# Three norms of a fp32 decoder step: sums in two parts, modulation products inside the waits, recurrent half of the output projection first

## The edit

For norms 2, 4 and 5 the squares of the last pair of blocks are no longer added to `sumsq` on VectorE; TensorE accumulates `sumsq` (all earlier pairs) and `part2` (the last pair) into one PSUM result, with up to four modulation products around the second part. The steps S_XBC and S_FF2 now take four products each, in that place; the steps before S_XBC lose four, the first two of S_FF2 had two each. Gains are made earlier, the samples' scaling is reordered, and low piece 3 is made in the norm after block 6. In the first step of the output projection the recurrent half is taken for both column pairs (pieces 0 to 3) before the SSD half (4 to 7), and all eight recurrent blocks are split ahead of norm 3. The order of `pieces_ahead` is not touched.

```diff
-                           (S_FF2, (2,) * 8), ...
+        GAP_STEPS = (S_XBC, S_FF2)
+        per_step = {S_XBC: 4, S_FF2: 4}
+        ... (2 * UPS + DNS, (2,) * 6), (S_FF2 + 2, (2,) * 6), ...
...
+            if step_of[a] in GAP_STEPS:
+                at = step_of[a] - (2 if a % 4 < 2 else 1)
...
+            t, half, group = what, j // 2, j % 2
+            if kind == "out" and t == 0:
+                half, group = group, half
...
+        def full_place(s, m):
+            return (m // 2 % 2, 8 * (m // 4) + 4 * (m % 2)) if s == S_OUT else (m // 4, 4 * (m % 4))
...
             def norm(n, shift, a0, h0, s, inserts):
+                ch.link(TT(samp[:, :, :], x[:, :, NT:COLS], gain[:, :, 1:9], ALU.mult))
                 dve.wait_ge(std_ready, n)
                 ch.link(dve.reciprocal(rstd[:, :], rstd[:, :]))
-                norm_samples()
-                TT(samp[:, :, :], samp[:, :, :], mods[:, shift, :, 1:9], ALU.add).then_inc(aff_ready, 1)
...
+                aff(0)
+                ch.link(TT(samp[:, :, :], samp[:, :, :], rstd[:, NT:COLS].unsqueeze(1).to_broadcast([P, KD, NB]), ALU.mult))
+                TT(samp[:, :, :], samp[:, :, :], mods[:, shift, :, 1:9], ALU.add).then_inc(aff_ready, 1)
+                aff(1)
+                lo(0)
+                dve.wait_ge(hhi_ready, a0 + 2)
+                TT(h_lo[:, :, NT:COLS], samp[:, :, :], h_hi[:, :, NT:COLS].bitcast(F32),
+                   ALU.subtract).then_inc(h_ready, 1)
+                for k in range(2, KD):
+                    aff(k)
+                    lo(k - 1).then_inc(h_ready, 1)
                     if k in inserts:
                         lo_piece(s, inserts[k], "full")
...
-                if squares:
+                if ends:
+                    TT(part2[:, :, :], xs, xs, ALU.mult).then_inc(sumsq_ready, 1)
+                elif squares:
...
                 if kind == "z" and u == 7:
-                    for k in range(4):
+                    for k in range(KW):
                         out_l_lo(k)
...
-                    mark = ch.add(dve.reciprocal(rstd[:, :], rstd[:, :]))
-                    for k in range(4, KW):
-                        out_l_lo(k)
-                    ch.wait(mark)
+                    ch.link(dve.reciprocal(rstd[:, :], rstd[:, :]))
...
-                    dve.memset(part2[:, 0, 0:1], 0.0).then_inc(sumsq_ready, 1)
                     lo_piece(S_FF2, 2, "full")
-                    lo_piece(S_FF2, 3, "full")
-                    make_gain(SC3, "g_ffn2")
-                    norm(4, SH3, N2 + KD, 3 * KD, S_FF2, {})
+                    norm(4, SH3, N2 + KD, 3 * KD, S_FF2, {6: 3})
...
+            def sums_and_products(n, step):
+                gap = products_at.get(step, ())
+                MM(b6[:, 0:COLS], ones[:, :], sumsq[:, 0, :], start=True, stop=False)
+                MM(b6[:, 0:COLS], ones[:, :], sumsq[:, 1, :], start=False, stop=False)
+                for a in gap[:1]:
+                    ada_product(a)
+                pe.wait_ge(sumsq_ready, n)
+                MM(b6[:, 0:COLS], ones[:, :], part2[:, 0, :], start=False, stop=False)
+                MM(b6[:, 0:COLS], ones[:, :], part2[:, 1, :], start=False, stop=True).then_inc(sumsq_spread, 1)
+                for a in gap[1:]:
+                    ada_product(a)
...
-                                if kind == "out" and what == 0 and m == 1:
+                                if s == S_OUT and m == 2:
                                     pe.wait_ge(y_placed, 16)
                                     sumsq_total(3)
```

More of the change, by code:

```diff
@@ L198, in build @@
         ada_sum = outcol[:, 0:512]
+        gap_sum = silu_g.rearrange("p a n -> p (a n)")[:, 0:512]
         _, first, rowbuf = layout([
@@ L338, in build @@
         assert s == S_END
-        per_step = {}
-        for at, counts in ((UPS, (3, 3, 3, 3, 2, 2, 2, 2)), (UPS + DNS, (4,) * UPS), (2 * UPS + DNS, (2,) * DNS),
-                           (S_FF2, (2,) * 8), (S_FF2 + UPS, (2,) * DNS), (S_FF2 + UPS + DNS, (2,) * 8)):
+        GAP_STEPS = (S_XBC, S_FF2)
+        per_step = {S_XBC: 4, S_FF2: 4}
+        for at, counts in ((UPS, (3, 3, 3, 3, 2, 2, 2, 2)), (UPS + DNS, (4,) * UPS), (2 * UPS + DNS, (2,) * 6),
+                           (S_FF2 + 2, (2,) * 6), (S_FF2 + UPS, (2,) * DNS), (S_FF2 + UPS + DNS, (2,) * 8)):
             for n, count in enumerate(counts):
@@ L357, in build @@
         for a in range(3 * KD, 11 * KD):
-            loads_at.setdefault(max(step_of[a - 4] + 1, step_of[a] - 1), []).append(a)
+            if step_of[a] in GAP_STEPS:
+                at = step_of[a] - (2 if a % 4 < 2 else 1)
+            else:
+                at = max(step_of[a - 4] + 1, step_of[a] - 1)
+            loads_at.setdefault(at, []).append(a)
         def stream(n):
@@ L418, in unit_source @@
                 return w_in[:, 4 * j:4 * j + 4, IN_COLS - P:IN_COLS]
-            t, half = what, j // 2
+            t, half, group = what, j // 2, j % 2
+            if kind == "out" and t == 0:
+                half, group = group, half
             col = {"xbc": 3 * W + (2 * t + half) * PAIR, "z": 2 * W + (2 * t + half) * PAIR,
@@ L422, in unit_source @@
             w = w_out if kind == "out" else w_in
-            return w[:, 8 * (j % 2):8 * (j % 2) + 8, col:col + PAIR]
+            return w[:, 8 * group:8 * group + 8, col:col + PAIR]
+        def full_place(s, m):
+            return (m // 2 % 2, 8 * (m // 4) + 4 * (m % 2)) if s == S_OUT else (m // 4, 4 * (m % 4))
         def quarter_unit(u):
@@ L574, in _ @@
             pool.wait_ge(piece_used, 8 * S_XBC)
+            pool.wait_ge(ada_used, 8 * KD)
             pool.memset(outcol[:, OUT_ROWS:], 0.0)
@@ L672, in ada_copy @@
                 act.wait_ge(ada_used, vec * KD + KD)
-                A(ada_sum[:, :], (b7 if vec == G1 else b4)[:, :], ACT.Copy).then_inc(ada_copied, 1)
+                A((gap_sum if vec == SC3 else ada_sum)[:, :], (b7 if vec == G1 else b4)[:, :], ACT.Copy).then_inc(ada_copied, 1)
             def quarter_copy(q):
@@ L695, in norm_hi @@
             def norm_hi(shift, a0, s, inserts):
-                act.wait_ge(aff_ready, a0 + 1)
-                A(h_hi[:, :, NT:COLS], samp[:, :, :], ACT.Copy).then_inc(hhi_ready, 1)
                 for k in range(KD):
-                    act.wait_ge(aff_ready, a0 + 2 + k)
+                    act.wait_ge(aff_ready, a0 + (2 + k if k else 1))
                     A(h_hi[:, k, 0:NT], ntile[:, k % 4, :], ACT.Identity,
                       bias=mods[:, shift, k, 0:1]).then_inc(hhi_ready, 1)
+                    if k == 0:
+                        act.wait_ge(aff_ready, a0 + 2)
+                        A(h_hi[:, :, NT:COLS], samp[:, :, :], ACT.Copy).then_inc(hhi_ready, 1)
                     if k in inserts:
@@ L862, in act_tasks @@
                 if kind == "z" and u == 7:
-                    act.wait_ge(piece_used, 8 * S_OUT - 2)
-                    for k in range(4):
+                    for k in range(KW):
+                        if k % 4 == 0:
+                            act.wait_ge(piece_used, 8 * S_OUT - 3 + k // 4)
                         A(h_hi[:, k, :], out_l[:, k, :], ACT.Copy).then_inc(hhi_ready, 1)
@@ L876, in act_tasks @@
                     norm_std(3, W)
-                    for k in range(4, KW):
-                        A(h_hi[:, k, :], out_l[:, k, :], ACT.Copy).then_inc(hhi_ready, 1)
                     act.wait_ge(piece_used, 8 * S_OUT)
@@ L1060, in norm, with aff @@
             def norm(n, shift, a0, h0, s, inserts):
+                ch.link(TT(samp[:, :, :], x[:, :, NT:COLS], gain[:, :, 1:9], ALU.mult))
                 dve.wait_ge(std_ready, n)
                 ch.link(dve.reciprocal(rstd[:, :], rstd[:, :]))
-                norm_samples()
-                TT(samp[:, :, :], samp[:, :, :], mods[:, shift, :, 1:9], ALU.add).then_inc(aff_ready, 1)
[L1069 to L1073, removed]
+                def aff(k):
                     if k >= 4:
@@ L1077, in norm, with lo, add_branch @@
                         ALU.mult, ALU.mult).then_inc(aff_ready, 1)
[L1078 to L1082, removed]
+                def lo(k):
+                    dve.wait_ge(hhi_ready, a0 + (2 + k if k else 1))
+                    return STT(h_lo[:, k, 0:NT], ntile[:, k % 4, :], mods[:, shift, k, 0:1],
+                               h_hi[:, k, 0:NT].bitcast(F32), ALU.add, ALU.subtract)
+                aff(0)
[9 more added lines that the diff above has]
+                    lo(k - 1).then_inc(h_ready, 1)
                     if k in inserts:
                         lo_piece(s, inserts[k], "full")
-                lo(KD - 1)
-            def add_branch(vec, s, par, before, n0, squares):
+                lo(KD - 1).then_inc(h_ready, 1)
+            def add_branch(vec, s, par, before, n0, squares, ends=False):
                 dve.wait_ge(piece_used, s)
@@ L1409, in dve_tasks @@
                     ch.link(dve.memset(sumsq[:, :, :], 0.0))
-                if kind == "out" and j in (1, 3):
```

(44 more changed lines are left out.)

## What the kernel has to compute

```python
mod = silu(c) @ w_ada + b_ada                 # 9 vectors: shift, scale, gate of three branches
h = rmsnorm(x, g_ffn1) * (1 + sc1) + sh1
x = x + 0.5 * g1 * swiglu(h, w_up1, w_down1)
h = rmsnorm(x, g_mix) * (1 + sc2) + sh2       # norm 2
xl, gl, z, xbc, dt = split(h @ w_in)
out_l = rg_lru(conv(xl)) * gelu(gl)           # recurrent half, 1024 wide
y = rmsnorm(ssd(conv(xbc), dt) * silu(z), ssd_norm_g)   # norm 3, SSD half, 1024 wide
x = x + g2 * (concatenate([out_l, y]) @ w_out)
h = rmsnorm(x, g_ffn2) * (1 + sc3) + sh3      # norm 4
x = x + 0.5 * g3 * swiglu(h, w_up2, w_down2)
shf, scf = split(silu(c) @ w_ada_f + b_ada_f)
y_out = rmsnorm(x, g_final) * (1 + scf) + shf # norm 5
```

## Where the time went without the edit

| what | value |
|---|---|
| median time, three runs | 2218.01 us |
| profiled execution: its own time, span | 2216.84 us, 2215.1 us |
| PE busy, PE weight loads busy | 2134.0 us (96%), 1976.6 us (89%) |
| VectorE busy, ScalarE busy | 1210.8 us (55%), 864.7 us (39%) |
| granted TensorE clock, mean | 0.986 |
| PE waits for h_lo of L1071 (norms 2 and 4) | 7.5 us, longest 5.0 |
| PE waits for h_lo of L1363 (recurrent half) | 3.7 us, longest 2.8 |
| PE waits for the mark of norms 2, 4 and 5 (L1491 and L1414) | 5.7 and 3.0 us |
| granted clock, 954 to 958, 958 to 962, 962 to 966 us | 0.50, 0.50, 0.83 |
| granted clock, 1252 to 1256, 1256 to 1260, 1260 to 1264, 1264 to 1268 us | 1.00, 0.61, 0.53, 1.00 |

### Profiler output for the unedited kernel

One profiled execution on the slowest core, in us unless ns is written; L12 is line 12 of the kernel. 1 busy time (PEld: TensorE's weight loads), 2 busy tenths in 40 slices (PEclk: granted clock), 3 DMA queues, 4 the chain that ended last, 5 costly groups with the idle time before them and its releaser, 6 DMA issues.

```text
span 2215.1 us, 39893 instructions
## 1 busy us (share of the span) xinstructions
PE 2134.0 (96%) x17357; PEld 1976.6 (89%) x17357; DVE 1210.8 (55%) x1664; ACT 864.7 (39%) x1066; POOL 126.6 (6%) x146
## 2 busy tenths in 40 slices
PE   6999999999999999989988898999999999999997
PEld 4888889888989889979988898999999999999996
DVE  4356576444444445577789867444444444444565
ACT  3433333333333333356565434333333333333333
POOL 0000000000000000011674000000000000000000
PEclk9999999999999999989999999999999999999997
DMA  9988896878888877746555475766567877745552
GB/s 357 336 291 300 282 317 220 319 280 311 307 311 306 312 269 271 243 152 182 165 166 165 128 239 182 280 234 209 190 239 277 283 258 265 251 160 175 160 178 80
DMA packets 394268, 534.15 MB, mean 241 GB/s; under 512 B 13031, under 2 KB 357999, under 8 KB 375407
## 3 DMA queue, kind: packets, MB, share of 16 engines
q1 hardware_dynamic: 371792, 519.28, 68.0%
q10 hardware_dynamic: 22303, 12.33, 1.9%
HBM read 524.37 MB, written 7.19 MB: 240 GB/s over the span
## 4 chain that ended last, share of the span: by engine, by line
PE 87%; DVE 6%; DMA 2%; ACT 1%; issue 1%; SPq 1%; POOL 1%; ACTq 0%; DVEq 0%; POOLq 0%
PE main L1604 23%; PE main L1605 22%; PE main L1606 22%; PE b L1539 5%; PE main L1670 4%; PE main L1672 4%; PE main L1671 4%; DVE w_lo L976 2%; DMA ada<-in_w_ada 1%; PE b L1549 1%; SPq L508 1%; PE b L1562 1%; DMA first<-in_w_ada 1%; ACT w_hi L660 0%; PE b L1526 0%
## 5 line engine op out<-in xcount | busy, mean ns | idle before, releaser
L976 DVE TENSOR_TENSOR w_lo<-raw,w_hi 128x1024 fp32r<-128x1024 f32 (+2 forms) x720 | 798.6, 1115 | 904.3 <-ACT w_hi L660 902.6
L660 ACT ACTIVATE w_hi<-raw 128x1024 fp32r<-128x1024 f32 (+2 forms) x720 | 684.9, 956 | 1082.2 <-PE main L1606 918.9
L1604 PE MATMUL main<-h_hi,w_hi 128*128 128x264 f32 x2960 | 854.4, 289 | 18.2 <-DVE h_lo L1071 7.5
L1605 PE MATMUL main<-h_lo,w_hi 128*128 128x264 f32 x2960 | 847.2, 286 | 0.0
L1606 PE MATMUL main<-h_hi,w_lo 128*128 128x264 f32 x2960 | 845.7, 286 | 0.0
L1604 PEld LDWEIGHTS main<-h_hi,w_hi 128*128 128x128 f32 x2960 | 563.1, 190 | 45.0 <-issue 26.5
L1605 PEld LDWEIGHTS main<-h_lo,w_hi 128*128 128x128 f32 x2960 | 561.8, 190 | 0.3
L1606 PEld LDWEIGHTS main<-h_hi,w_lo 128*128 128x128 f32 x2960 | 561.5, 190 | 0.0
L1604 PE MATMUL main<-act_hi,w_hi 128*128 128x264 f32 x1408 | 403.1, 286 | 0.0
L1606 PE MATMUL main<-act_hi,w_lo 128*128 128x264 f32 x1408 | 400.4, 284 | 0.0
L1605 PE MATMUL main<-act_lo,w_hi 128*128 128x264 f32 x1408 | 399.9, 284 | 0.0
(11 more groups left out here) (249 smaller groups left out, 992.7 us busy)
## 6 DMA issues: line engine op xcount, KB each, us to landing
raw<-in_w_up SPq DMA_DIRECT2D x132, 1024.0 KB, 5.4
ada<-in_w_ada SPq DMA_DIRECT2D x112, 1024.0 KB, 9.0
raw<-in_w_down SPq DMA_DIRECT2D x96, 768.0 KB, 5.0
raw<-in_w_up SPq DMA_DIRECT2D x88, 512.0 KB, 5.3
raw<-in_w_in SPq DMA_DIRECT2D x36, 1024.0 KB, 5.3
ada<-in_w_ada_f SPq DMA_DIRECT2D x32, 1024.0 KB, 8.8
ada<-in_w_ada SPq DMA_DIRECT2D x56, 512.0 KB, 7.8
raw<-in_w_down SPq DMA_DIRECT2D x32, 512.0 KB, 7.8
```

The source lines that it names most:

```text
L660: A(split_view(w_hi, m, kind), raw_piece(m, kind), ACT.Copy).then_inc(hi_done, 1)
L976: TT(split_view(w_lo, m, kind), raw_piece(m, kind), split_view(w_hi, m, kind).bitcast(F32), ALU.subtract).then_inc(lo_done, 1)
L1604: MM(out, wh, hi[:, k, :], start=k == 0, stop=False)
L1605: MM(out, wh, lo[:, k, :], start=False, stop=False)
```

## Expected

TensorE was taken to bound the kernel except at the four norms, where a VectorE chain holds it. Products -5.4, norms 2 and 4 -2.4, norm 5 -2, output projection +1.5 gave -8.3 us, so 2210 us, range 2206.5 to 2214.

## On the chip

Change in run time: -0.28%.

The changed kernel takes 2212.49 us (median of ten runs, 2209.94 to 2214.68); the kernel before, in the same comparison, 2218.53 us (2216.44 to 2220.12). The ratio is 0.9972, 95% interval 0.9964 to 0.9981: 6.0 us faster. The profiled execution took 2210.34 us, with a span of 2208.6 us and a mean granted clock of 0.988.

The account below looks back on a forecast made before the run.

Parts of the forecast that it names:

- its opening step: Whole kernel: TensorE bounds it, except at the four norms, where a VectorE chain holds it; no size of its own.
- six modulation products: Norms 2 and 4: six products leave TensorE's busy stretches for the gaps, 0.9 us each, about -5.4 us.
- The forecast's way to the other side: Gaps: four products find 1 MB loads late, TensorE waits 5 us each, costlier norm 3 restart; about 2220 us, no own chance.
- The shorter sum chains: Norms 2 and 4: -1.0 to -1.4 us each, -2.4 in all; norm 5: about -2 us.
- The weight piece whose low part is now made between the blocks: Norms 2 and 4: low piece 3, hidden before, now costs VectorE 1.24 us between blocks.
- the reordered samples: Norms 2 and 4: the samples' new order brings 0.4 us more.
- half of the TensorE sum goes: Norms 2, 4 and 5: the chain loses half of the TensorE sum; in norm 5 about half of 2.15 us.
- the low part of weight piece 2: Norms 2 and 4: this VectorE piece (1.24 us) sets the reciprocal's start, some 1.9 us sooner.
- The new order of the output projection: After norm 3: brings nothing, TensorE idles some 7 us for low piece 3, restarts at half clock; about +1.5 us.
- the four earlier splits are free: Norm 3: four splits move from behind the reciprocal to before the sum, VectorE chain as long as before.

## Review

### Why the prediction was right, and where it was not

The forecast was 2210 us with a range of 2206.5 to 2214 and a large chance of faster; measured were 2212.49 us, 6.0 us less than before. The side and the range held, the range partly by luck: two of its terms were off and one was missing, and they partly cancelled. The missing one comes from its opening step, that TensorE bounds the kernel except at the four norms. In the mixers between norms 2 and 3 VectorE and GpSimd hold TensorE, and there the change lost 2.2 to 3.4 us.

**The main cause: six modulation products left the busy stretches.** Eight products now run in TensorE's waits at norms 2 and 4, where two did. With the sums in two parts, the output projection in its old order and all products in their old places the kernel took 2216.93 us, and with the products moved as well 2210.32 us: 6.6 us. With the products alone put back into the changed kernel it took 2220.84 us, 8.3 us more than the changed kernel and no faster than the kernel before. The forecast priced a product at 0.9 us, its own duration, and the six at 5.4 us. That was a little low: the traces give 4.5 us for the four ahead of norm 2 (from the last products that both kernels have to the last x update it took 55.05 us before and 50.50 us changed, the same in every trace with either placing) and 2.0 us for the two behind norm 4, so about 1.1 us each. The forecast's way to the other side, that the four products of a wait find their loads late, did not occur: behind the parts of the sum they follow one another without a wait, three of them in 2.78 us.

**The shorter sum chains: right in shape, too large in one term.** The forecast had norms 2 and 4 at 1.0 to 1.4 us each and norm 5 at 2 us, 4.4 us in all. The traces give 1.0 or 0.9 for norm 2 (in the first trace 5.46 to 3.74 us ahead of the reciprocal, 16.45 to 17.20 behind it), 1.2 or 0.8 for norm 4 and 1.9 or 0.9 for norm 5, depending on which of two traces of the kernel before one takes: 4.0 or 2.7 us. The weight piece whose low part is now made between the blocks costs about what was forecast: 0.75 us net of the reordered samples (1.24 less 0.4 forecast). The step that failed is "half of the TensorE sum goes". After the last squares TensorE still has two matmuls to do, as many as before; what shortens them is the clock. In one trace of the kernel before, the sums of norm 5 took 2.15 us at 1.2 GHz, in the other 1.2 us at 2.4 GHz. In the changed kernel they take 1.2 us in all three norms. The kernels with the sum in two parts have 18 such sums in six traces, none of them at 1.2 GHz; the kernel before has three of nine in three traces. In the new kernels TensorE works on the first part of the sum just before and idles 0.1 us (with a product in between) or 1.1 us (without), not 2.9. In norm 5 the term is worth 1.0 us when the clock had fallen and nothing when it had not. Also, the low part of weight piece 2 did not set the start of the reciprocal, as the forecast had it: the reciprocal waited 0.5 us more for the root on ScalarE.

**The new order of the output projection: the mechanism right, its cost a little too small.** The forecast was that it brings nothing, because the low part of piece 3 is made only behind norm 3, and that the longer wait costs 1.5 us in half clock. TensorE waits 7.9 us there, restarts at half clock with the same five pieces left, and the stretch to norm 4 is 1.49 us longer than in the old order (88.88 and 87.39 us). With that one piece made ahead of the root of norm 3, the same stretch took 86.00 us and the wait 4.4 us, so what held TensorE was the low part of piece 3. But 0.8 us of it were lost ahead of the norm, and the kernel took 2210.35 us, no less than the 2210.32 us with the old order: even so the new order gained nothing over the old one. The step that was slightly off is that the four earlier splits are free: they put off the reciprocal by 1.4 us and shorten what follows it by 1.2, so the order costs 1.7 us in all by these traces. By medians it is 2.2 us with the moved products (2210.32 and 2212.49 us, with ranges that overlap) and 3.9 us without them (2216.93 and 2220.84 us, eleven runs each), where the traces give 1.9.

**What was missing: the mixers became about 3 us longer.** Between the first and the eighth pair of gate products the kernel before took 121.6 and 122.7 us in two traces, and five kernels with the new sums (the changed one and four with one or two of its parts undone or moved) 124.9 to 125.9. VectorE's convolutions and GpSimd's state updates run against each other there: one convolution took 5.1 us in the changed kernel and 2.6 before. VectorE was busy for 103.4 and 102.9 us between these gates in the two traces before, and for 105.5 to 106.7 us in the five, with the same instructions. With GpSimd's updates cut from 128 to 8 columns it was 75.8 us in the kernel before and 75.5 in the changed one, both took 101.0 us between these gates, each interval within 0.01 us of the other's, and the kernel before was 23 us faster. So the loss is in how the two engines meet, and not in any work of the change. What in the change sets the other meeting was not found. One candidate, GpSimd's first writes, which now wait for products and start 6.0 us after the last x update of norm 2, is out: with the products in their old places they start at once, as before, and the gates still took 125.5 us. The first difference that both traces before share against all five is in the convolution behind the second scans. TensorE feels it at the fifth and the sixth of the eight pairs of gates. The changed kernel in its timeline:

```profile
1134.63 1.22 PE L1792 MATMUL b<-cval,gates_w 128*128 128x264 f32 x2 [4.03 <-DVE cval L1190]
1146.67 0.68 PE L1792 MATMUL b<-cval,gates_w 128*128 128x264 f32 x2 [2.54 <-issue]
```

The kernel before, the same two:

```profile
1139.32 0.68 PE L1766 MATMUL b<-cval,gates_w 128*128 128x264 f32 x2 [2.78 <-DVE cval L1171]
1148.10 0.68 PE L1766 MATMUL b<-cval,gates_w 128*128 128x264 f32 x2 [0.83 <-issue]
```

The waits before the gates grew from 2.8 to 4.0 us and from 0.8 to 2.5 us, and the two matmuls behind the longer wait run slower (1.22 us, not 0.68). The Trainium skill, page SBUF — State Buffer, section "Who interferes with whom", states that a VectorE instruction with two inputs in SBUF contends with a GpSimd instruction that reads SBUF, that the port pair they share is an exclusive lock, and that the order of issue decides who blocks. These instructions are of that kind, and the traces agree: the last instruction of the convolution, on 8 columns, takes 1.00 us beside the full updates and 0.23 us beside the cut ones.

The sum as measured, changed kernel against each trace of the kernel before: products -6.5, norms -4.0 or -2.7, output order +1.7, mixers +3.4 or +2.2 us. That is -5.4 or -5.3 us, of the 6.0 us of the medians.

### What to carry to other kernels

Work put into an engine's wait is worth what it cost where it stood, here 1.1 us for a product of 0.9. It also keeps TensorE's clock up for what follows: behind norm 2 it was 1.00 with the products in the wait and 0.50 with the sums in two parts alone. Here that saved nothing, since VectorE set the pace (17.20 us from the reciprocal to the first low piece both times). Before reordering matmuls to fill a wait, check that both operands will be ready: here the weights' low part stood behind the very chain that caused the wait, and one piece moved ahead of it was worth 2.9 us of that stretch, 2.1 us in all. Where VectorE and GpSimd run two-input instructions side by side, the time of that stretch is not a property of its code alone; compare stages from at least two traces before a gain of a few us is booked.

### What the runs showed that was not expected

GpSimd, 6% of the span by busy time and 1% of the chain, costs the kernel before 23 us with its state updates (2218.53 to 2195.52 us with fifteen sixteenths of their columns left out). Most of it comes through VectorE: its busy time between the first and the eighth gates falls from 103.4 to 75.8 us, and 5.1 us of waits for GpSimd's products go as well.

A wait of 2.0 us in front of the dt step sometimes lowers TensorE's clock and sometimes not. The kernel before, by windows:

```profile
990.00:994.00 4.00, 1.96 (x17) 1.77 (x16) 3.58 (x3) 3.33 (x7) 0.33 (x2) 1.00 1.09 357
994.00:998.00 4.00, 4.00 (x23) 4.00 (x22) 2.92 (x9) 1.69 (x3) 0.87 (x6) 0.57 1.10 347
```

and the changed kernel at the same place:

```profile
985.00:989.00 4.00, 2.00 (x16) 1.82 (x16) 3.59 (x3) 3.38 (x7) 0.43 (x2) 1.00 1.08 357
989.00:993.00 4.00, 4.00 (x35) 4.00 (x34) 2.90 (x8) 1.59 (x3) 0.78 (x5) 1.00 1.10 348
```

The stage from the dt step to the first gates took 72.8 to 73.0 us in six of the nine traces and 74.4 us in three, one of the kernel before and two of changed kernels: a step of 1.5 us that belongs to the run and not to the code. The wait in front of the dt step was 1.84 to 2.04 us in these three and 1.90 to 2.12 us in the six. The Trainium skill, page TensorE: Matmul & The Clock Gate, section "Part 1: The HAM clock gate", states that the number of matmuls at the low clock from a kernel's start varies from run to run of one kernel; these traces show the like in mid-kernel. It may be one reason why ten runs of the changed kernel spread over 4.7 us.
